# Regrouping waits and products in a SwiGLU FFN: row turn one step later, SiLU and gate ahead of weights, tail by row tile and halves

**Profiler page.** One profiled execution on the slowest core, in us unless ns is written; L12 is line 12 of the kernel. 1 busy time (PEld: TensorE's weight loads), 2 busy tenths in 40 slices (PEclk: granted clock), 3 DMA queues, 4 the chain that ended last, 5 costly groups with the idle time before them and its releaser, 6 DMA issues.

```text
span 718.3 us, 9281 instructions; the slowest of 8 cores (708.7 to 718.3 us)
## 1 busy us (share of the span) xinstructions
PE 668.9 (93%) x3202; PEld 513.5 (71%) x3202; DVE 446.4 (62%) x819; ACT 360.4 (50%) x581; POOL 144.6 (20%) x371
## 2 busy tenths in 40 slices
PE   4999999989779998999999999999979999999993
PEld 3888888878669996666455665458768888888882
DVE  3867488895558667688518997155844545464426
ACT  3735577774156345976795333564242434334320
POOL 0057455650023222222223200101000000000001
PEclk9999999999979999999999999999999999999997
DMA  8923122262452239000000084003754445545001
GB/s 251 298 95 116 59 89 76 72 180 90 124 162 93 70 69 222 10 2 2 1 0 2 1 271 172 1 12 164 292 181 171 175 176 175 187 177 200 22 1 59
DMA packets 23423, 81.21 MB, mean 113 GB/s; under 512 B 3280, under 2 KB 11216, under 8 KB 18000
## 3 DMA queue, kind: packets, MB, share of 16 engines
q1 hardware_dynamic: 22576, 75.37, 30.9%
q0 software_dynamic: 800, 5.24, 3.8%
HBM read 76.93 MB, written 1.05 MB: 109 GB/s over the span
## 4 chain that ended last, share of the span: by engine, by line
PE 81%; DVE 7%; DMA 5%; ACT 3%; POOL 2%; issue 2%; POOLq 0%; SPq 0%; DVEq 0%; ACTq 0%
PE bank L491 17%; PE bank L1934 15%; PE bank L1509 11%; PE bank L2005 8%; PE bank L465 4%; PE bank L1450 4%; PE bank L1497 3%; PE bank L1485 3%; PE bank L1953 3%; DMA p_x_raw<-in_x_tiles 2%; PE bank L1496 2%; PE bank L538 1%; PE bank L475 1%; DMA a_k<-in_consts 1%; DVE p_x_lo L815 1%
## 5 line engine op out<-in xcount | busy, mean ns | idle before, releaser
L2063 DVE TENSOR_TENSOR f_w_lo<-f_w_raw,f_w_hi 128x2048 fp32r<-128x2048 f32 x33 | 75.5, 2292 | 84.5 <-ACT f_w_hi L2017 84.4
L2017 ACT ACTIVATE f_w_hi<-f_w_raw 128x2048 fp32r<-128x2048 f32 x33 | 63.0, 1916 | 97.0 <-PE bank L1934 68.6
L491 PE MATMUL bank<-p_w_hi,p_x_hi 128*128 128x480 f32 (+1 forms) x256 | 98.2, 384 | 12.3 <-DVE p_x_lo L815 9.0
L1509 PE MATMUL bank<-a_p,v_all 128*65 128x512 f32 (+3 forms) x272 | 102.5, 460 | 0.0
L1567 ACT ACTIVATE a_p<-bank 128x512 f32<-128x512 f32 (+3 forms) x140 | 64.1, 466 | 69.4 <-PE bank L1497 68.8
L491 PE MATMUL bank<-p_w_hi,p_x_lo 128*128 128x480 f32 (+1 forms) x256 | 96.2, 376 | 0.0
L491 PE MATMUL bank<-p_w_lo,p_x_hi 128*128 128x480 f32 (+1 forms) x256 | 96.1, 375 | 0.0
L1934 PE MATMUL bank<-f_w_hi,f_h_hi 128*128 128x512 f32 x168 | 68.0, 405 | 3.1 <-DVE f_h_lo L2110 3.1
L1485 PE MATMUL bank<-q_hh,k_t 128*128 128x512 f32 (+3 forms) x136 | 67.3, 494 | 3.0 <-DMA a_k<-in_consts 1.9
L1934 PE MATMUL bank<-f_w_lo,f_h_hi 128*128 128x512 f32 x176 | 69.4, 394 | 0.0
L1934 PE MATMUL bank<-f_w_hi,f_h_lo 128*128 128x512 f32 x168 | 67.2, 400 | 0.0
(11 more groups left out here) (299 smaller groups left out, 1426.5 us busy)
## 6 DMA issues: line engine op xcount, KB each, us to landing
f_w_raw<-in_w_all SPq DMA_DIRECT2D x37, 1024.0 KB, 5.6
p_x_raw<-in_x_tiles SPq DMA_DIRECT2D x32, 512.0 KB, 3.6
q_w_raw<-in_w_q SPq DMA_DIRECT2D x8, 656.0 KB, 11.3
a_k<-k_t POOLq DMA_DIRECT2D x5, 512.0 KB, 9.7
a_k<-in_consts POOLq DMA_DIRECT2D x5, 512.0 KB, 11.6
p_w_raw<-in_w_k SPq DMA_DIRECT2D x8, 240.0 KB, 16.7
p_w_raw<-in_w_v SPq DMA_DIRECT2D x8, 224.0 KB, 4.7
q_x_raw<-in_xq_t SPq DMA_DIRECT2D x8, 128.0 KB, 8.6
```

Source lines behind the costliest of these rows:

```text
L491: mm = pe.matmul(z_ps[n % 2][:, 0:cols], x_slot(xs, n)[:, k], ws[:, k, 0:cols], start=(k == 0 and i == 0), stop=(k == KT - 1 and i == 2))
L1509: pe.matmul(ps_o[n % 2][0:rows, :].rearrange("p (h q) -> p h q", h=4)[:, :, q0:q1], v, p_t[:, s % P_RING, 0:4 * (q1 - q0)].rearrange("p (h ...
L2017: act.activation(piece_hi(i), piece_raw(i), ACT.Copy).then_inc(w_hi_done, 1)
L2063: dve.tensor_tensor(piece_lo(i), piece_raw(i), piece_hi(i).bitcast(F32), ALU.subtract).then_inc(w_lo_done, 1)
```

**Starting point.**

| | us |
|---|---|
| device time, median of 3 | 717.53 |
| lowest of 3 | 717.41 |
| device time of the profiled execution | 720.15 |
| span of its slowest core (core 5) | 718.3 |
| spans of the 8 cores | 708.7 to 718.3 |

**Computes.**

```python
def hybrid_layer(x, positions, w_in, b_in, ..., w_out, ln1_g, ln1_b, w_gate, w_up, w_down, ln2_g, ln2_b):
    ...   # o_dsa, o_nsa: two groups of attention heads, (B, 2048, 512) each
    mixed = jnp.concatenate([group_rms(o_dsa), group_rms(o_nsa)], axis=-1) * mix_gain
    h = layer_norm(ALPHA * x + mixed @ w_out, ln1_g, ln1_b)
    ffn = (jax.nn.silu(h @ w_gate) * (h @ w_up)) @ w_down
    return layer_norm(ALPHA * h + ffn, ln2_g, ln2_b)
```

**Change tried.**

1. Near the end of attention, TensorE's turn of row tile 0 of the normalised attention output (and the high and low copies of it) moves one step of the attention loop later (`close + 2` to `close + 3`, `close + 3` to `close + 4`).
2. For chunk 0, `up` does the eight products of the high half of the activations first, and waits for the low half only ahead of its four; each half of the 1024 inputs is waited for by itself. TensorE no longer waits for all low halves ahead of the first piece.
3. ScalarE does one dummy SiLU on one column ahead of row tile 1's high copies, and `silu(0, T)` and `gate(0, T)` move ahead of the weights' `high_w` and `low_w` of pieces 8 and on.
4. The last three of the 11 down pieces are multiplied for T = 0 and then for T = 1. The last piece goes by output half, and VectorE takes each half when it is done.
5. The last step of the second norm, and the store, go by halves of 512 columns.

```diff
--- before.py
+++ after.py
@@ -1541,7 +1541,7 @@
                 pv(s - PV_LAG)
             for n in plan.finish.get(s, ()):
                 turn_out(n)
-            if s == close + 2:
+            if s == close + 3:
                 pe.wait_ge(scaled, len(EARLY_GROUPS))
                 pe.wait_ge(max_done, len(max_no))
                 pe.wait_ge(aug_out, len(quads))
@@ -1600,7 +1600,7 @@
                     if k:
                         act.wait_ge(squared, k)
                     act.activation(mix["junk"][:, :], oacc[:, T, half * HALF:(half + 1) * HALF], ACT.Square, scale=HALF ** -0.5, accum_out=mix["ssq"][:, T, half:half + 1]).then_inc(squared, 1)
-            if s == close + 3:
+            if s == close + 4:
                 for half in range(2):
                     act.wait_ge(rows_turned, half + 1)
                     act.activation(mix["o_hi"][0][:, 4 * half:4 * half + 4], ps_side[half][:, :].rearrange("p (k n) -> p k n", k=4), ACT.Copy).then_inc(rows_hi, 1)
@@ -1817,6 +1817,7 @@
 LO_RING = 8
 HI_RING = 3
 FIRST_PIECES = 4
+LAST_PIECES = 3


 def mixing_operands(mem):
@@ -1855,8 +1856,8 @@

     w_used = sem("f_w_used")
     o_turned, o_hi_done, o_lo_done = sem("f_o_turned"), sem("f_o_hi_done"), sem("f_o_lo_done")
-    y_full = sem("f_y_full")
-    aggr_done, rstd_done, normed = sem("f_aggr_done"), sem("f_rstd_done"), sem("f_normed")
+    y_full, z_full, final = sem("f_y_full"), sem("f_z_full"), sem("f_final")
+    aggr_done, rstd_done, centred, normed = sem("f_aggr_done"), sem("f_rstd_done"), sem("f_centred"), sem("f_normed")
     h_turned, h_hi_done, h_lo_done = sem("f_h_turned"), sem("f_h_hi_done"), sem("f_h_lo_done")
     silu_done, g_done = sem("f_silu_done"), sem("f_g_done")
     g_turned, g_hi_done, g_lo_done = sem("f_g_turned"), sem("f_g_hi_done"), sem("f_g_lo_done")
@@ -1896,9 +1897,10 @@
                 sp.wait_ge(w_used, 2)
             sp.dma_start(piece_raw(i), ap["w_all"][i]).then_inc(w_ld[i % LO_RING], 16)
         for T in range(QT):
-            sp.wait_ge(normed, 2 * (QT + T + 1))
-            sp.dma_start(out[T * P:(T + 1) * P, :], x_in[:, T]).then_inc(out_ld, 16)
-        sp.wait_ge(out_ld, 16 * QT)
+            for half in range(2):
+                sp.wait_ge(final, 2 * T + half + 1)
+                sp.dma_start(out[T * P:(T + 1) * P, half * HALF:(half + 1) * HALF], x_in[:, T, half * HALF:(half + 1) * HALF]).then_inc(out_ld, 16)
+        sp.wait_ge(out_ld, 32 * QT)

     @block.gpsimd
     def _(pool):
@@ -1928,6 +1930,15 @@

             c, half = divmod(i - OUT_PIECES, 2)
             pw = [w.rearrange("p (k n) -> p k n", k=4) for w in (piece_hi(i), piece_lo(i))]
+            if c == 0:
+                pe.wait_ge(h_hi_done, 2 * T + half + 1)
+                for k in range(4):
+                    for w in range(2):
+                        pe.matmul(gu_bank(c, T)[:, :], h_hi[:, 4 * half + k, T * P:(T + 1) * P], pw[w][:, k], start=(half == 0 and k == 0 and w == 0), stop=False)
+                pe.wait_ge(h_lo_done, 2 * T + half + 1)
+                for k in range(4):
+                    mm = pe.matmul(gu_bank(c, T)[:, :], h_lo[:, 4 * half + k, T * P:(T + 1) * P], pw[0][:, k], start=False, stop=(half == 1 and k == 3))
+                return mm
             for k in range(4):
                 hs = [x[:, 4 * half + k, T * P:(T + 1) * P] for x in (h_hi, h_lo)]
                 for n, (a, w) in enumerate(((0, 0), (0, 1), (1, 0))):
@@ -1964,7 +1975,7 @@
                 mm.then_inc(y_full, 1)

         def turn_h(T):
-            pe.wait_ge(normed, 2 * (T + 1))
+            pe.wait_ge(normed, T + 1)
             for half in range(2):
                 for k in range(4):
                     mm = pe.transpose(o_turn_bank(T, half)[:, k * P:(k + 1) * P], h[:, T, (4 * half + k) * P:(4 * half + k + 1) * P], ident[:, :])
@@ -1973,7 +1984,6 @@

         for T in range(QT):
             turn_h(T)
-            pe.wait_ge(h_lo_done, 2 * (T + 1))
             for i in range(OUT_PIECES, OUT_PIECES + FIRST_PIECES):
                 pe.wait_ge(w_lo_done, i + 1)
                 mm = up(i, T)
@@ -1988,25 +1998,36 @@
                     mm = up(i, T)
                 mm.then_inc(w_used, 1)
             turn_g(c - 1)
-        for j in range(DOWN_PIECES):
+        def down(j, T, order):
+
             i = OUT_PIECES + UP_PIECES + j
+            pw = [w.rearrange("p (k n) -> p k n", k=2) for w in (piece_hi(i), piece_lo(i))]
+            for number, (k, half) in enumerate(order):
+                gs = [x[:, 2 * j + k, T * P:(T + 1) * P] for x in (g_hi, g_lo)]
+                for n, (a, w) in enumerate(((0, 0), (0, 1), (1, 0))):
+                    mm = pe.matmul(down_bank(T, half)[:, :], gs[a], pw[w][:, k, half * HALF:(half + 1) * HALF],
+                                   start=(j == 0 and k == 0 and n == 0), stop=(j == DOWN_PIECES - 1 and k == 1 and n == 2))
+                if j == DOWN_PIECES - 1 and number % 2:
+                    mm.then_inc(z_full, 1)
+            return mm
+
+        by_key, by_half = ((0, 0), (0, 1), (1, 0), (1, 1)), ((0, 0), (1, 0), (0, 1), (1, 1))
+        for j in range(DOWN_PIECES - LAST_PIECES):
             if j == 1:
                 turn_g(F_CHUNKS - 1)
-            pe.wait_ge(w_lo_done, i + 1)
+            pe.wait_ge(w_lo_done, OUT_PIECES + UP_PIECES + j + 1)
             pe.wait_ge(g_lo_done, j + 1)
             if j == 0:
                 pe.wait_ge(g_done, QT * (F_CHUNKS - 1))
-            pw = [w.rearrange("p (k n) -> p k n", k=2) for w in (piece_hi(i), piece_lo(i))]
             for T in range(QT):
-                for k in range(2):
-                    gs = [x[:, 2 * j + k, T * P:(T + 1) * P] for x in (g_hi, g_lo)]
-                    for half in range(2):
-                        for n, (a, w) in enumerate(((0, 0), (0, 1), (1, 0))):
-                            mm = pe.matmul(down_bank(T, half)[:, :], gs[a], pw[w][:, k, half * HALF:(half + 1) * HALF],
-                                           start=(j == 0 and k == 0 and n == 0), stop=(j == DOWN_PIECES - 1 and k == 1 and n == 2))
-                if j == DOWN_PIECES - 1 and T == 0:
-                    mm.then_inc(y_full, 1)
+                mm = down(j, T, by_key)
             mm.then_inc(w_used, 1)
+        pe.wait_ge(g_lo_done, DOWN_PIECES)
+        for T in range(QT):
+            for j in range(DOWN_PIECES - LAST_PIECES, DOWN_PIECES):
+                if T == 0:
+                    pe.wait_ge(w_lo_done, OUT_PIECES + UP_PIECES + j + 1)
+                down(j, T, by_half if j == DOWN_PIECES - 1 else by_key)

     @block.scalar
     def _(act):
@@ -2038,14 +2059,17 @@
             if T:
                 for i in range(OUT_PIECES + 2, OUT_PIECES + FIRST_PIECES):
                     high_w(i)
+                act.activation(sg[:, 1, QT - 1, 0:1], ident[:, 0:1], ACT.Silu)
             for half in range(2):
                 act.wait_ge(h_turned, 2 * T + half + 1)
                 act.activation(h_hi[:, 4 * half:4 * half + 4, T * P:(T + 1) * P], o_turn_bank(T, half)[:, :].rearrange("p (k n) -> p k n", k=4), ACT.Copy).then_inc(h_hi_done, 1)
-        for c in range(F_CHUNKS + 1):
+        for T in range(QT):
+            silu(0, T)
+        for c in range(1, F_CHUNKS + 1):
             for i in range(max(OUT_PIECES + 2 * c + 2, OUT_PIECES + FIRST_PIECES), OUT_PIECES + 2 * c + 4):
                 if i < OUT_PIECES + UP_PIECES + 2:
                     high_w(i)
-            if c:
+            if c > 1:
                 for T in range(QT):
                     silu(c - 1, T)
             if c >= 2:
@@ -2071,20 +2095,33 @@
             dve.tensor_tensor(g_lo[:, 2 * c:2 * c + 2, :], bank[4 + c % 2][:, :].rearrange("p (f n) -> p f n", f=2), g_hi[:, 2 * c:2 * c + 2, :].bitcast(F32),
                               ALU.subtract).then_inc(g_lo_done, 1)

-        def norm(n, dst, skip, y, g, b):
-
-            for half in range(2):
-                cols = slice(half * HALF, (half + 1) * HALF)
-                own.add(dve.scalar_tensor_tensor(dst[:, cols], skip[:, cols], ALPHA, y(half)[:, :], ALU.mult, ALU.add))
-                own.settle()
-                own.add(dve.bn_stats(stats[:, n, half], dst[:, cols]))
+        def moments(n, dst, skip, y, half):
+            cols = slice(half * HALF, (half + 1) * HALF)
+            own.add(dve.scalar_tensor_tensor(dst[:, cols], skip[:, cols], ALPHA, y[:, :], ALU.mult, ALU.add))
+            own.settle()
+            own.add(dve.bn_stats(stats[:, n, half], dst[:, cols]))
+
+        def centre(n, dst, g):
             own.settle()
             dve.bn_aggr(aggr[:, n], stats[:, n].rearrange("p a s -> p (a s)")).then_inc(aggr_done, 1)
             dve.wait_ge(aggr_done, n + 1)
-            dve.scalar_tensor_tensor(dst, dst, aggr[:, n, 0:1], mix[g][:, :], ALU.subtract, ALU.mult).then_inc(normed, 1)
-            dve.wait_ge(normed, 2 * n + 1)
+            dve.scalar_tensor_tensor(dst, dst, aggr[:, n, 0:1], mix[g][:, :], ALU.subtract, ALU.mult).then_inc(centred, 1)
+
```

(30 more changed lines are left out.)

**Outcome.** Faster: a run takes 1.5% less time than it did.

The changed kernel takes 708.16 us (median of 5 runs), the kernel before 717.42 us (median of 5 runs, those of the table above among them). The ratio is 0.9849, with a 95% interval from 0.9827 to 0.9872: 9 to 12 us faster, 1.5%. Runs in which one die was held at a lower clock (two of the five after, one of the five before) are left out of the ratio.

A forecast was written before the change was run, and what follows sets the result against it. From attention's end TensorE bounds the kernel, with a tail that VectorE ends; gains in waits and tail, 1.5 + 1.3 + 2.3 + 4.8 = 9.9 us, gave 707.6 us, range 705.2 to 710.6.

The forecast's parts named there:

- the later turn of the attention rows: Near attention's end: one attention step run first hides TensorE's 1.6 us wait for the scaled rows; gain 1.5 us.
- the high products first: Chunk 0's products: each row tile starts about 1.3 us sooner, but only row tile 1's counts; gain 1.3 us.
- the first gate: TensorE's wait behind a 1.92 us weight copy and 1.28 us table load, both now off the path; gain 2.3 us.
- the tail: Kernel's end: row tile 0's 6.1 us norm and half of row tile 1's moments hidden under products; gain 4.8 us.
- no weight piece would be missed: Pieces 8 and 9 come a microsecond or more early, the last high piece some 1.2 us before row tile 0.
- the steps it listed: After TensorE's end at 705.8: 1.4 second half, 0.2, 1.6 GpSimd, two half steps of 0.65; last store about 710.5.
- row tile 0's share: Its earlier start at chunk 0 is lost: row tile 1's turn already waited 0.56 us for VectorE's norm.
- The two long ScalarE copies: Slower case: piled ahead of an exponential by the later row turn; with weight starvation and delayed piece 8, some 719 us; 0.01.

**Why the prediction was right, and where its reasons were off.**

The forecast was 707.6 us (705.2 to 710.6), the measured time 708.16. It was a sum of four gains, 9.9 us: 1.5 for the later turn of the attention rows, 1.3 for the high products first, 2.3 for the first gate and 4.8 for the tail. Measured within each core they are 1.6, 1.3, 2.7 and 5.0, with 0.2 lost elsewhere. In all it is 10.4 us on cores whose clock did not fall in that time (269.3 to 258.9 us from attention's closing steps to the end), and 10.8 by the ratio, whose interval of 9 to 12 us holds both.

**The main cause is the tail, 5.0 of the 10.4 us.** From TensorE's last weight load to the end of the kernel it was 13.1 us before and 8.1 after; put alone on the old kernel, the new end takes 714.28 us against 718.85 (ratio 0.9937) with the same 8.1 us tail. The reason given was that VectorE's 6.1 us norm of row tile 0 would be hidden under the last products and half of row tile 1's moments too. With only the last down piece instead of three done row tile by row tile, as in the old kernel, the tail is 11.4 us; with three but without the halves, 9.85. So hiding row tile 0 is worth 3.3 us and the halves 1.75. The forecast that no weight piece would be missed held as well: TensorE waits for none in the down products.

The forecast size of 4.8 came near by two errors that nearly cancel, which is luck. The forecast put the last store 4.7 us after TensorE's end, though the steps it listed (1.4, 0.2, 1.6 and twice 0.65) sum to 4.5; the trace has 5.0 to the end of the norm, with 1.86 us on GpSimd's account, hand-overs included, and 1.41 for the two half steps. So the norm gave 9.4 - 5.0 = 4.4 us, less than forecast. The other 0.6 us is a term that the forecast put at nothing: the last store is of half the size, and the kernel ends 2.44 us after the norm's last step instead of 3.06.

**The first gate: the size was near, the reason was wrong in one half.** The forecast took TensorE's wait for the first gate (2.3 us) as lying behind a weight copy and a table load on ScalarE, and credited both the new order and the early table load. The weight copy was on the path, the table load was not; behind the copy came VectorE's low part of the same piece, which the forecast didn't name. From the turn of row tile 1 of h to the turn of the first gate it is 15.6 us before and 11.7 after. With the gate put back behind the weights and the table still loaded early, that stretch is 14.4 us: the loss of 2.7 is the full price of the wait, though SiLU was done 1.7 us before the gate began. What held the gate was VectorE, busy for 2.29 us with the low part of weight piece 9. The early load gave nothing in either order: in the new one the stretch is 11.7 us with it and without it, and in the old one it is 14.4 us with it against 15.6 - 1.3 = 14.3 without (the old kernel, less what the high products first are worth). The old trace had it already: SiLU ended at 536.57, and VectorE was busy until 536.93.

```profile
534.62 1.28 ACT L2023 ACT_TABLE_LOAD   x1
535.91 0.66 ACT L2023 ACTIVATE f_silu<-bank 128x256 f32<-128x256 f32 x2
```

```profile
534.64 2.29 DVE L2063 TENSOR_TENSOR f_w_lo<-f_w_raw,f_w_hi 128x2048 fp32r<-128x2048 f32 x1 [0.50 <-ACT f_w_hi L2017]
536.85 0.75 DVE L2067 TENSOR_TENSOR f_silu<-f_silu,bank 128x256 f32<-128x256 f32 x2
```

These are ScalarE's and VectorE's timelines of the kernel before. Its chain of waits, in order of time, goes from the weight copy through the low part to the gate, and not through SiLU:

```profile
532.68 1.93 ACT f_w_hi L2017
534.61 0.02 issue
534.64 2.29 DVE f_w_lo L2063
536.93 0.67 DVE f_silu L2067 x2
537.60 0.04 issue
537.65 0.66 PE bank L1924 x4
```

The term was also 0.4 too small: it was read off the idle time before the matmul (2.28 us), whose neighbours' ends are modelled, and the idle time before the weight load (2.71 us in the same trace) was the right one here. That is no rule: at the turn of the attention rows the two are 1.62 and 2.5 us, and 1.6 was gained.

The Trainium skill ("ScalarE: Activation LUTs", What ACT_TABLE_LOAD costs) has 1283 ns for the load. The trace agrees with 1.28 us. The same section has some 2.66 us for a whole switch of tables, with a drain; by that, as an estimate, SiLU in the old kernel, behind a weight copy that ended at 534.60, would have ended at 534.60 + 2.66 + 0.66 = 537.9, a microsecond after VectorE was free, and the early load would have paid. The measurement decides against it: SiLU began at 535.91, at the end of the load, and the early load gained nothing.

**The high products first: right, with the right loss.** The change lets TensorE start on the products of the high halves of h without waiting for the low halves. The two waits for the low halves summed to 3.1 us, and the forecast counted only 1.3, since row tile 0's share would turn into a longer wait for VectorE's norm. That happened: the wait ahead of the turn of row tile 1 grew from 0.56 to 1.83 us, the time between the turns of the two row tiles stayed at 15.1 us, with the new order and with the old one, and going back to the old order cost 1.3 us, all of it behind row tile 1.

**The turn of the attention rows one step later: 1.6 us, forecast 1.5.** TensorE's wait of 1.6 us for the scaled rows is gone from the trace, and the stretch from attention's closing steps to the output projection shrank from 36.4 to 34.8 us. The two long ScalarE copies that now follow each other made no new wait of TensorE. No run has this part alone; the stretch holds no other edit of the change, and it is 36.4 us in both kernels with the old place of the turn and 34.8 in the six with the new one.

A term that the sum lacked is small: 0.2 us came back between the first gate's turn and the down products. It goes with the gate's place (104.8 us with the gate ahead of the weights, 104.6 with it behind); its cause stays open.

**What to carry to other kernels.**

When one engine's stream is full, price a reordering by its idle times, and ask of each whether the next wait is set by the same engine: of two waits of 3.1 us in all that the high products first attacked, only 1.3 us was gained, since the first one's share turned into a longer wait for the next norm. Where two queues meet ahead of a wait (here those of ScalarE and VectorE ahead of the first gate), compare the ends in both before blaming the more conspicuous instruction; the table load looked guilty, and a plain subtraction on VectorE was. At the end of a kernel, finish one tile early enough that its whole epilogue fits under the remaining products (here 6.1 us of epilogue and 2.8 us a piece, so three pieces; two were not run).

**What the hardware showed that was not expected.**

**A wait of TensorE can cost more than its length.** On 4 of the 8 cores of the kernel before, TensorE ran for about 3 us at half speed: on two of them around the end of its wait for the first gate, on the other two some 12 us earlier, behind the turn of row tile 1 of h and its waits. Windows of 3 us before the change (us; busy and count of PE, PEld, DVE, ACT and POOL; granted clock; DMA share; GB/s), first core 5 at the first gate:

```profile
533.00:536.00 3.00, 2.37 (x11) 1.58 (x9) 2.50 (x2) 2.97 (x3) 0.00 (x0) 1.00 0.89 317
536.00:539.00 3.00, 1.35 (x8) 1.18 (x9) 2.19 (x4) 2.37 (x3) 0.00 (x0) 0.96 0.95 380
539.00:542.00 3.00, 3.00 (x9) 2.32 (x8) 1.70 (x1) 0.00 (x0) 0.00 (x0) 0.50 0.69 289
542.00:545.00 3.00, 3.00 (x14) 2.44 (x13) 0.00 (x0) 0.00 (x0) 0.00 (x0) 0.97 0.00 0
```

Then core 0 at the turn of row tile 1 of h:

```profile
512.00:515.00 3.00, 1.28 (x10) 0.93 (x9) 1.49 (x3) 1.08 (x2) 0.00 (x0) 1.00 0.00 0
515.00:518.00 3.00, 3.00 (x8) 2.39 (x9) 0.00 (x0) 0.00 (x0) 0.00 (x0) 0.58 0.02 5
```

The granted clock falls to 0.50 (the 0.58 is the mean of a window that takes in the fall), that is to 1.2 of 2.4 GHz, after a stretch in which TensorE was busy 1.35 or 1.28 of 3 us, and comes back. It costs those cores 1.6 us (270.9 against 269.3 us from attention's closing steps to the end). At the first gate it struck 6 of the 24 cores of the three kernels that have that wait (the kernel before, the same with the new end, and the changed kernel with the gate put back), and none of the 40 of the other five. At the turn of row tile 1, whose waits every kernel has in some form, it struck 5 of the same 24 and 2 of the 40. So taking the gate's wait away took away the first kind; the second is not explained by it, and with one profiled execution of each kernel the runs don't show what decides which cores are struck. The slowest core of the profiled execution before (core 5) was struck and that of the one after was not, which would account for the ratio showing a little more than the stages; the other executions have no trace to show it. With the gate put back, the time to the end is 261.4 us on cores that were spared and 262.9 on those struck.

The Trainium skill ("TensorE: Matmul & The Clock Gate", What's actually happening) names these two levels and says that activity decides which is granted. The rows agree with the levels, and the clock fell after stretches with waits.

**A table load that the compiler places runs ahead of the wait of the activation that needs it** (1.28 us at 519.57, the SiLU at 525.05), so in a queue with idle time before that wait it costs nothing: the kernel with the load placed so and the one with the early load both take 258.9 us from attention's closing steps to the end.
